# Loading the experts' down weights from ScalarE's queue instead of SyncE's

### What is the reference?

```python
N_EXPERTS = 32; D_MODEL = 1024; D_FF = 512; SEQ = 512   # 2 experts per token, both in one group of 4

def expert_block(args):
    xblk, e = args
    h = jax.nn.silu(xblk @ w_gate[e]) * (xblk @ w_up[e])
    return h @ w_down[e]
...
for i in range(DEPTH):                                   # DEPTH = 2
    ...
    x = layer_norm(ALPHA * x + y, ln1_g[i], ln1_b[i])
    m = grouped_moe(x.reshape(nb * seq, d), router_w, router_b,
                    w_gate[i], w_up[i], w_down[i]).reshape(nb, seq, d)
    x = layer_norm(ALPHA * x + m, ln2_g[i], ln2_b[i])
```

### What does the change do?

SyncE's loop over the stream now loads only gate and up units. The down units of experts 2 to 30 are loaded by ScalarE, each one right behind the copy of the down result whose weights lay in the same buffer (the first behind the silu of expert 0). The down unit of the last expert stays with SyncE. Buffers and bytes are the same.

```diff
                         for n in range(UNITS, len(STREAM) - 1):
-                            unit_free(n - UNITS)
-                            load_unit(sp, l, n)
+                            if STREAM[n][0] == "gu":
+                                unit_free(n - UNITS)
+                                load_unit(sp, l, n)
...
                         for e in range(N_EXPERTS):
                             activate(e)
+                            if e == 0:
+                                load_unit(act, l, UNITS + 1)
                             if e:
                                 put_out(e - 1)
+                                if e + 2 < LAST:
+                                    load_unit(act, l, STREAM.index(("dn", e + 2, 0)))
```

### Where does the old version spend its time?

How to read it: one execution, slowest core, us unless ns; L and a number is a source line. 1 busy time by engine, 2 the same in 40 slices (tenths; PEclk the granted TensorE clock), 3 DMA queues, 4 the chain that set the end, 5 groups by cost and what they waited for, 6 DMA issues and landing times. The chain is left out here.

```text
span 1525.8 us, 16014 instructions
## 1 busy us (share of the span) xinstructions
PE 1358.8 (89%) x6550; PEld 723.2 (47%) x6550; DVE 500.8 (33%) x1028; ACT 282.6 (19%) x483; POOL 53.5 (4%) x68
## 2 busy tenths in 40 slices
PE   6999885999999889888799997594999999898985
PEld 5878673333333333325487876483333333333331
DVE  1455663222122122121544218755121221121221
ACT  3122320011111011011443123421010110110110
POOL 1000010000000000000000000010000000000000
PEclk9999986999999999999899998795999999999998
DMA  8530539999999999998131120419999999999994
GB/s 252 193 84 0 207 138 373 430 427 426 427 426 429 426 426 428 427 428 311 56 111 56 55 82 30 192 50 381 406 427 426 426 429 426 428 427 426 428 428 208
DMA packets 72085, 463.73 MB, mean 304 GB/s; under 512 B 10824, under 2 KB 31304, under 8 KB 47176
## 3 DMA queue, kind: packets, MB, share of 16 engines
q1 hardware_dynamic: 67400, 454.26, 72.3%
q0 software_dynamic: 4608, 8.40, 1.6%
HBM read 458.44 MB, written 12.58 MB: 309 GB/s over the span
## 5 line engine op out<-in xcount | busy, mean ns | idle before, releaser
L993 PE MATMUL bank<-ring,xT 128*64 128x512 f32 x2048 | 461.8, 599 | 44.4 <-DMA ring<-in_w_pack 42.2
L993 PEld LDWEIGHTS bank<-ring,xT 128*64 128x64 f32 x2048 | 143.3, 137 | 320.3 <-issue 260.9
L1030 PE MATMUL bank<-ring,hidT 128*64 128x512 f32 x1024 | 234.3, 599 | 3.2 <-DMA ring<-in_w_pack 1.3
L1211 DVE COPY xT<-bank 128x512 f32<-128x512 f32 x64 | 44.3, 692 | 465.2 <-PE bank L979 465.2
L1030 PEld LDWEIGHTS bank<-ring,hidT 128*64 128x64 f32 x1024 | 68.2, 136 | 159.4 <-issue 145.5
L1135 ACT ACTIVATE hid<-bank 128x256 f32<-128x256 f32 x64 | 24.6, 384 | 469.1 <-PE bank L993 469.1
L1141 ACT COPY y<-bank 128x512 f32<-128x512 f32 x64 | 37.5, 586 | 343.4 <-PE bank L1030 343.4
L979 PEld LDWEIGHTS bank<-x_sb 128*128 128x128 f32 x512 | 65.1, 200 | 59.1 <-issue 47.1
L979 PE MATMUL bank<-x_sb 128*128 128x128 f32 x512 | 76.9, 296 | 11.9 <-DMA x_sb<-x_rows,tok_of_slot 11.9
L1221 DVE COPY hidT<-bank 128x256 f32<-128x256 f32 x64 | 27.1, 423 | 182.5 <-PE bank L1005 182.5
L1047 PE MATMUL bank<-y,x_sb 64*128 64x512 f32 x256 | 72.3, 641 | 1.4 <-ACT y L1141 1.4
(11 more groups left out here) (270 smaller groups left out, 1429.5 us busy)
## 6 DMA issues: line engine op xcount, KB each, us to landing
ring<-in_w_pack SPq DMA_DIRECT2D x190, 2048.0 KB, 32.1
ring<-in_mlstm_w_in SPq DMA_DIRECT2D x6, 2048.0 KB, 7.7
ring<-in_conv_w_in SPq DMA_DIRECT2D x18, 512.0 KB, 6.5
ring<-in_w_out SPq DMA_DIRECT2D x2, 4096.0 KB, 14.4
ring<-in_w_kv_mem SPq DMA_DIRECT2D x2, 2048.0 KB, 23.5
x_rows<-x_sb SPq DMA_DIRECT2D x8, 512.0 KB, 2.6
ring<-in_w_pack SPq DMA_DIRECT2D x4, 1024.0 KB, 39.5
ring<-in_mem SPq DMA_DIRECT2D x2, 1024.0 KB, 19.6
```

The costliest lines, as they stand in the source:

```text
L993: last = nc.tensor.matmul(GU_BANK[e % 2][64 * f:64 * f + 64, :], xgT[e // 2 % 2][:, 4 * h + c, 64 * (e % 2):64 * (e % 2) + 64], gu[:, c, f ...
L1030: last = nc.tensor.matmul(Y_BANK[e % 2][64 * n:64 * n + 64, :], hidT[e % 2][:, c, 64 * f:64 * f + 64], dn[:, f, c, 512 * n:512 * n + 512], ...
L1211: V.tensor_copy(xgT[q % 2][:, 4 * h:4 * h + 4, :], o[:, :].rearrange("p (c r) -> p c r", c=4)).then_inc(xcopied, 1)
```

### How long did it take before?

| | before |
|---|---|
| time, median of 3 runs | 1527.96 us (1527.43 to 1530.69) |
| profiled execution: time / span | 1527.54 us / 1525.8 us |
| TensorE matmul busy | 1358.8 us (89%) |
| VectorE busy | 500.8 us (33%) |
| ScalarE busy | 282.6 us (19%) |
| moved by DMA | 463.73 MB, mean 304 GB/s |
| granted TensorE clock, mean | 0.955 |

### What did the forecast say?

The prediction took the weight stream, 16 DMA engines full at 427 GB/s, as the bound. A loss between 4.9 and 8.6 us, taken as 7, in each of two layers gave +14 us on 1528: 1542 us, range 1533 to 1548.

### What happened to the run time?

Change in run time: +0.67%.

| | before | after |
|---|---|---|
| time, median of 5 runs each | 1529.98 us (1527.43 to 1530.69) | 1541.14 us (1535.68 to 1541.49) |
| ratio after / before | | 1.0067, 95% interval 1.0047 to 1.0087 |
| profiled execution: time / span | 1527.54 / 1525.8 us | 1541.14 / 1539.3 us |
| moved by DMA | 463.73 MB | 463.72 MB |
| TensorE matmul busy | 1358.8 us | 1374.7 us |

What follows compares the result with a forecast made beforehand.

Steps and rivals of the forecast that it cites:

- The forecast increase: Both layers' expert phases: 7 us lost at the end of each, +14 us or 0.9% in all.
- the end of the stream as fixed: Expert phase: the change removes no byte, so the time T at which the last unit lands should stay.
- queues are served side by side: Weight loads: not served by age, so a down unit on its own queue lands some two experts before its use.
- The lower bound: End of each layer: down unit 30 landed early, last gate/up unit lands at T - 4.9, so +4.9 us at least.
- the upper bound: End of each layer: TensorE comes late too and starts the last half near T - 1.2, so +8.6 us.
- about 2.5 units, 12 us, late: Mid-phase: gate and up units land later by about 2.5 units, 12 us, as down units no longer wait behind them.
- the second half of expert 29: End of each layer: it lands with about 5.5 units left (T - 27); TensorE then needs 13.5 and 12.3 us for two experts.
- 9.8 us after the start of the last half: Kernel before, phase end: last gate/up half starts at 1497.85 with two units still to come, at about T - 9.8.
- ScalarE's issues: Expert phase: the load issues added to ScalarE fall into its idle time.

### Why was the prediction right?

The prediction was 1542 us, and 1541.14 us were measured. That they lie 0.9 us apart is in part luck: the prediction added 14 us to 1528 us, but the median of the kernel before was 1529.98 us in the five runs of the comparison, so that the medians differ by 11.2 us (10.2 us by the ratio, 7 to 13). The forecast increase was somewhat large, and the lower base made up for it.

**The bound.** The prediction took the weight stream as the limit and the end of the stream as fixed. It was so: 427 GB/s in both kernels from 1300 to 1400 us, and in layer 1 the stream ended some 444.0 us after the first matmul of the expert phase, where it had ended after some 444.2 us.

**The main cause: down units overtake.** The prediction said that queues are served side by side, so that a down unit on a queue of its own passes the gate and up units for which TensorE waits. After the change a down unit landed 14.4 us after issue and a gate/up unit 36.7 us (medians), where the median of all had been 32.1 us. That this order, and only at the end of each phase, makes the loss was shown by two runs. With only the last three movable down units of each layer (experts 28 to 30) on ScalarE's queue the kernel took 1542.1 us against 1528.57 us, the whole loss. With only those of experts 2 to 19 there it took 1528.09 us, no loss. In the middle of a phase a delay of gate and up units is repaid: TensorE needs 13.1 to 13.3 us for an expert and the stream 14.7 us. At the end the last expert's work begins later, and behind it stands the rest of the layer, which takes as long as before: from there to the end of the kernel 24.2 us after and 24.4 us before.

The Trainium skill, in "DMA: Bandwidth & Descriptors", section "Queues, rings and completion order", says that each DMA engine takes turns between the queues that have work, a packet at a time. By that rule the trace agrees in kind: the later request landed first. An even share of 427 GB/s would bring 2.10 MB in 9.8 us, an estimate from this case's rate; 14.4 us were measured from issue to landing. If the share makes the difference, the short queue had less than half, and no run here shows why.

**The size.** The prediction bounded the delay of each layer between 4.9 us (one unit less behind the last gate/up unit) and 8.6 us (TensorE itself late by then), and took 7. From a phase's first gate/up matmul to the end of its last the profiles show 438.3 and 438.7 us before, 446.7 and 445.1 us after, so +8.4 us in layer 0 and +6.4 us in layer 1. The lower bound never came into play: in both layers TensorE was still behind when the last gate/up unit had landed, and ran the last expert's two halves without a wait, which is the case of the upper bound. In layer 0 that working came out nearly whole. In layer 1 it was too large, and 7 us, a choice between the bounds, lay near the mean of the two (7.4) without a reason for it.

**Where the last wait lay.** The prediction held gate and up units about 2.5 units, 12 us, late at every expert, and made the second half of expert 29 the last that TensorE waits for. In layer 0 it was: that half started 416.1 us after the phase's first matmul, 11.4 us later than before. In layer 1 the last wait was for the second half of expert 30, which started after 429.5 us, 9.7 us or two units later than before; from there TensorE made up 3.3 us, so that 6.4 us were left. Nor were the waits even: in the middle of a phase the long ones, of 2 to 4.7 us, came mostly two to four experts apart, with none or short ones between.

**Two small misses that pull against each other.** The prediction had the stream end 9.8 us after the start of the last half in the kernel before; it ended 9.1 us after it (1497.85 to 1507.0), which takes 0.7 us off the forecast of 8.6 us. And it left out the clock. Behind most of the longer waits the granted clock fell, and a half expert took 5.0 to 6.5 us in place of 3.65. In the middle this is hidden, since the next landing comes later still: the run with the early down units alone had such halves (5.21, 5.22 and 5.35 us) and lost nothing. It counts behind the last wait of a phase. Layer 0's last wait was followed by a half of 5.35 us, 1.7 us more, which by itself is most of what separates its +8.4 from layer 1's +6.4; no run takes this term alone. It is not the main cause: with only the last three down units moved, layer 0's last wait was followed by a half at full clock, and the layer still lost 6.8 us.

**ScalarE's issues cost nothing that can be seen.** With all units from the 20th on issued by ScalarE, in the order of the stream, the kernel took 1527.39 us against 1528.30 us (ratio 0.9988, interval 0.9974 to 1.0001). The Trainium skill, in "DMA: Bandwidth & Descriptors", section "Issuing engines are not separate DMA queues", says that loads run on the same 16 engines whichever engine issues them, and that a second issuer saves issue time alone. The trace agrees: that kernel too moved 427 GB/s from 1300 to 1400 us.

### What carries over to other kernels?

In this kernel, which a stream of loads bounds, a second queue added no bandwidth (427 GB/s with one and with two); it changed the order in which the bytes landed. A queue with little in it overtook one with a long backlog (14.4 us against 36.7 us). So a stream that is used in order is best kept in order on one queue, whichever engine issues it. If loads have to be split, the last few before the end of a phase must still arrive in the order of need: there a unit that comes early makes another one late, and no slack follows to repay it.

### What did the runs show of the hardware that was not expected?

- A DMA issue can hold its engine for long. A weight unit's issue took 0.33 us (median) even where the median unit landed only 36 us after it. With everything issued by ScalarE in the order of the stream, the load of `mem` behind the weights (1 MB) held ScalarE for 18.77 us, and a 2 MB slab behind that for 6.23 us; the same load of `mem` held SyncE for 21.88 us in the kernel before and 7.80 us in the kernel after. It held SyncE for 0.58 us only where it was issued after the last gate/up unit had landed. No run takes apart what sets these times. On ScalarE the long issue delayed a copy, for which TensorE waited 4.92 us; on SyncE no such wait was seen.
- Long waits mostly brought the granted clock down. In the kernel after, 10 of the 11 waits for gate and up units of 1.95 us or more were followed by a half of 5.0 to 6.5 us, and those of 1.91 and 1.94 us by one of 3.65 us; the waits of 1.1 to 1.3 us, of which the kernel before has one or two in each of the later experts, were there always followed by 3.65 us. But length alone does not decide it: four waits of 2.96 to 3.01 us were followed by a half at full speed, one in the kernel after, two with the early down units alone moved and one with the last three alone.
